# Convolution units in two forms: 256 columns in three passes, or 512 columns with the halves added by VectorE

## The chip, the cores and the metric

One core of one Trainium2 chip runs the whole program in one launch. The metric is the device time of an execution in microseconds. The engines are TensorE (PE, with its weight loads PEld), VectorE (DVE), ScalarE (ACT), GpSimd (POOL) and SyncE (SP, which issues the weight transfers). They run their own instruction streams and wait for one another by semaphores.

## The reference, cut to what matters

Two transformer blocks of two kinds run on 256 tokens of width 1024. The first block has two layers, and each has an FFN, a mixing sublayer, a cross attention and a second FFN. The change touches the mixing sublayer alone, whose first part is this:

```python
def parallel_head_groups(u, cos, sin, w_in, conv_w, ret_log_gamma, a_log, dt_bias, gdn_norm_w, w_out):
    proj = u @ w_in
    rq, rk, rv, rg, qkv, z, a, bl = jnp.split(proj, IN_SPLITS, axis=-1)
    o_ret = retention_group(rq, rk, rv, rg, cos, sin, ret_log_gamma)
    o_gdn = gdn_group(qkv, z, a, bl, conv_w, a_log, dt_bias, gdn_norm_w)
    return jnp.concatenate([o_ret, o_gdn], axis=-1) @ w_out

def gdn_group(qkv, z, a, bl, conv_w, a_log, dt_bias, norm_w):
    qkv = jax.nn.silu(centred_depthwise_conv(qkv, conv_w))
    q, k, v = jnp.split(qkv, 3, axis=-1)
    l2n = lambda t: t * lax.rsqrt(jnp.sum(t * t, axis=-1, keepdims=True) + NORM_EPS)
    q = l2n(q) * GDN_HEAD_DIM ** -0.5
    k = l2n(k)
    g = -jnp.exp(a_log) * jax.nn.softplus(a + dt_bias)
    ...
```

`qkv` has 1536 columns. Retention weighs its scores for each of four heads with a decay, exp of (distance of tokens) x (log gamma of the head and direction).

## The kernel before

**Numbers.** Every weight unit is 128 x 2048 values of fp32, 256 columns of a weight matrix. ScalarE rounds it to a high part (`split`, the tile `whi`), and GpSimd computes the low part (`wlo`, line 401). Activations are kept transposed, also as a high and a low part (`uT`). A product is the sum of three: high by high, high by low, low by high. Four units have high parts at a time (`RING`), five are landed (`LAND`), so ScalarE splits unit n + 4 when unit n is done (`split_to`).

**Two ways of a unit on TensorE.** `proj_T` runs, for each of two column tiles and eight depth steps, the three products one after the other with 256 moving columns (`mm3`, lines 1983 to 1985); both tiles go into one bank of PSUM. `rows_unit`, which the FFN uses, lets the high weights meet the high and the low part of the activations side by side, 512 moving columns (line 2017), and then the low weights meet the high part, 256 columns (line 2023). It uses two banks, one for each tile, and leaves two halves in each that are still to be added: in the FFN ScalarE copies the low half to SBUF, and VectorE adds it to the high half.

**The convolution stage** of each layer (m0 is the layer's first mixing unit). TensorE's order is written out by hand: the pair for retention's values (`first_pair`), units m0+2 and m0+3 (`proj_T` into banks 2 and 3), a narrow product for `a` and `bl`, units m0+4 and m0+5 (banks 4 and 5), a small transpose, units m0+6 and m0+7 (banks 6 and 7). They are called unit j = 0 to 5 of the convolution here. Then come four products with a matrix of ones that sum the squares of q and k over a head (line 2357), the projections of retention's queries and keys (`proj_T(0)`, `proj_T(1)`, `proj_T(6)`, `proj_T(1)`), and between them the gate sums (lines 2420 to 2422, which need `g_ready`) and the running sums (line 2395), whose results come back split in two parts (`run_hi` by ScalarE, `run_lo` by VectorE) to be read by line 2386 in the middle of `proj_T(6)`.

VectorE's order: four decay arguments (lines 1410 to 1413, tiles `dret`), the convolutions of units 0 and 1, a copy of `abT`, those of units 2 and 3, the gate's small steps, units 4 and 5, the normalisation of q and k (line 1504, which needs `l2_scale`), the gate, the rotations. A convolution is eight multiply-adds from PSUM (line 1422); they add to the centre tap that ScalarE has written.

ScalarE's order: four exponentials of the arguments (line 711), and then for each unit a wait for TensorE, two centre taps and one split; behind unit 4's split both `conv_out` (Silu and squares of q, then of k), then unit 5, the logarithms and exponentials for the norms, the softplus of the gate, a swap of halves for the rotation, `conv_out` of v, `run_hi`, and the next swap.

A wait is written `wait_ge(semaphore, count)`. On TensorE `acquire(b, reader)` waits until the last reader of bank b is done, and notes the next one. Since a `Prog` counts for each engine what it has waited for, a count of `conv` is the number of convolutions finished.

Of the kernel before, what the change touches and what calls it, by code (L numbers as in the profile page):

```python
# [19 lines left out]
AF = mybir.ActivationFunctionType  # L20
ALU = mybir.AluOpType
# [3 lines left out]
SEQ = 256  # L25
# [108 lines left out]
def build(nc, a, out):  # L134
    ctx = ExitStack()
    with ctx:
# [70 lines left out]
        def halves(b, i):  # L207

            return psum[:, b:b + 2, i * SEQ:(i + 1) * SEQ]
        gate_low, up_low = h_tok[1].rearrange("p (a b) -> p a b", a=2), h_tok[0].rearrange("p (a b) -> p a b", a=2)  # L210

# [215 lines left out]
        def _(act):  # L427
# [3 lines left out]
            def fn(o, i, f, **k):  # L431
                return act.activation(o, i, f, **k)  # L432
# [220 lines left out]
            for L in range(DEPTH):  # L653
# [54 lines left out]
                tok_out(1, 1)  # L708
                for h in range(HEADS):
                    act.wait_ge(sems["ret_arg"], p.count("ret_arg"))  # L710
                    fn(dret[h], dret[h], AF.Exp).then_inc(sems["ret_decay"], 1)

                def conv_out(g):
# [8 lines left out]
                for j in range(6):  # L722
                    act.wait_ge(sems["unit_done"], m0 + 2 + j + 1)
                    for i in range(2):
                        c = S_CV + 5 * (2 * j + i) + 2
                        r = fn(cout[:, 2 * j + i, :], bank[2 + j][:, i * SEQ:(i + 1) * SEQ], AF.Identity,
                               scale=small[:, c:c + 1])
                    r.then_inc(sems["center_tap"], 1)
                    split_to(m0 + 2 + j + 1)
                    if j == 4:  # L730
                        conv_out(0)
                        conv_out(1)
# [33 lines left out]
                fn(run[0:8, :, :], bank[4][0:8, :].rearrange("p (a b) -> p a b", a=2), AF.Copy).then_inc(sems["run_hi"], 1)  # L766
                swap(1)
                act.wait_ge(sems["cs_cols"], p.count("cs_cols"))
                fn(gat[:, :, 32:40], gat[:, :, 24:32], AF.Exp)
# [378 lines left out]
        def _(dve):  # L1148
# [230 lines left out]
            for L in range(DEPTH):  # L1379
# [28 lines left out]
                rel = cst[:, C_REL:C_REL + 512].rearrange("p (a b) -> p a b", a=2)  # L1408
                for h in range(HEADS):
                    ts(dret[h], rel, 0.0, small[:, S_LG + h:S_LG + h + 1], ALU.max, ALU.mult)  # L1410
                    ts(sw[h % 2], rel, 0.0, small[:, S_LG + 4 + h:S_LG + 5 + h], ALU.min, ALU.mult)
                    dve.drain()
                    tt(dret[h], dret[h], sw[h % 2], ALU.subtract).then_inc(sems["ret_arg"], 1)
                    dve.drain()

                def convolve(j):
                    dve.wait_ge(sems["center_tap"], p.count("center_tap"))
                    for k in (0, 1, 3, 4):
                        n0, n1 = max(0, 2 - k), min(SEQ, SEQ + 2 - k)
                        for i in range(2):  # L1420
                            o = cout[:, 2 * j + i, n0:n1]
                            r = stt(o, bank[2 + j][:, i * SEQ + n0 + k - 2:i * SEQ + n1 + k - 2], cv[:, 2 * j + i, k:k + 1], o,
                                    ALU.mult, ALU.add)
                        if k < 4:
                            dve.drain()
                    r.then_inc(sems["conv"], 1)
# [72 lines left out]
                convolve(4)  # L1499
                convolve(5)  # L1500
                for j in range(4):
                    dve.wait_ge(sems["l2_scale"], p.count("l2_scale"))
                    k = slice(2 * j, 2 * j + 2)
                    stt(cout[:, k, :], cout[:, k, :], float(P) ** -0.5 if j < 2 else 1.0, sq[:, k, :], ALU.mult, ALU.mult)\
                        .then_inc(sems["qk_unit"], 1)
# [462 lines left out]
        def _(pe):  # L1968
# [360 lines left out]
            for L in range(DEPTH):  # L2329
# [4 lines left out]
                first_pair((0, 1), ("tok_out", "tok_out"))  # L2334
                for j in range(2):
                    proj_T(2 + j, "conv", uT)
                pe.wait_ge(sems["ab_lo"], p.count("ab_lo"))
# [5 lines left out]
                r.then_inc(sems["dve_bank0"], 1)  # L2343
                for j in range(2, 4):
                    proj_T(2 + j, "conv", uT)
                acquire(0, "dve")
                for t in range(NT):
                    r = pe.transpose(bank[0][:, t * 16:(t + 1) * 16], abT[0:16, t * P:(t + 1) * P], ident[0:16, 0:16])
                r.then_inc(sems["dve_bank0"], 1)
                for j in range(4, 6):  # L2350
                    proj_T(2 + j, "conv", uT)

                for j in range(4):
                    if j % 2 == 0:
                        pe.wait_ge(sems["squares"], p.count("squares"))
                    acquire(2 + j, "act")
                    pe.matmul(bank[2 + j][:, :], ones, arena[:, 512 * j:512 * (j + 1)], start=True, stop=True)\
                        .then_inc(sems[f"act_bank{2 + j}"], 1)

# [53 lines left out]

                proj_T(0, "rotated", uT)
                proj_T(1, "rotated", uT)
# [591 lines left out]
```

## Time and profile before

| | us |
|---|---|
| median of 3 runs (1920.94 to 1921.07) | 1920.99 |
| the profiled execution | 1921.06 |
| its span, first to last instruction | 1919.3 |
| busy TensorE / GpSimd / ScalarE / VectorE | 1905.6 / 1545.1 / 1083.2 / 723.5 |
| line 2017 (512 columns), 1632 matmuls, busy | 389.0 |
| line 1983 on `uT` and `whi` (256 columns), 768 matmuls, busy | 222.5 |

Matmuls are pipelined: their rows overlap, and the mean of one (390 ns for 512 columns) is longer than the distance between two starts. What a unit costs is therefore read from where one unit starts to where the next one does. Idle time of an engine other than the one that sets the end costs nothing by itself.

### The profile page before, as it was taken

What the parts mean: (1) busy time and instruction counts of PE and PEld (TensorE: products, weight loads), DVE (VectorE), ACT (ScalarE), POOL (GpSimd) and SP (SyncE); (2) the same over time, 40 slices, a digit from 0 to 9 for tenths busy, and PEclk for the clock granted to TensorE, in tenths of its full rate; (3) what the DMA queues carried; (4) which work ended last, traced back from release to release, by engine and by line L of the source; (5) the groups of instructions that cost most, each with busy time, mean ns of one, the idle gap of its engine ahead of it and who ended that gap; (6) DMA issues with size and microseconds to landing.
All of it is one profiled execution on the core that took longest, in us unless ns stands there. A gap on an engine that the chain in (4) does not pass through costs nothing.

```text
span 1919.3 us, 28415 instructions
## 1 busy us (share of the span) xinstructions
PE 1905.6 (99%) x11291; PEld 1682.6 (88%) x11291; DVE 723.5 (38%) x1456; ACT 1083.2 (56%) x1449; POOL 1545.1 (81%) x1228
## 2 busy tenths in 40 slices
PE   9999999999999999999999999999999999999998
PEld 7888989988888888889999888888999998888887
DVE  3332867422311222138574231113677632122112
ACT  6545674456644575456744665446666667545443
POOL 7997886666899799979776759997767787888995
PEclk9999999999999999999999999999999999999999
DMA  8554543153655565545323536555443444545552
GB/s 341 192 195 157 217 151 114 67 177 116 228 182 197 187 234 187 197 176 198 132 89 110 198 111 218 185 189 215 151 158 137 154 154 154 178 177 205 197 182 103
DMA packets 48804, 331.51 MB, mean 173 GB/s; under 512 B 5536, under 2 KB 6432, under 8 KB 10656
## 3 DMA queue, kind: packets, MB, share of 16 engines
q1 hardware_dynamic: 44208, 314.61, 45.0%
q10 hardware_dynamic: 4464, 15.09, 2.3%
q8 instruction: 89, 1.46, 0.3%
q14 instruction: 43, 0.35, 0.1%
HBM read 328.63 MB, written 1.05 MB: 172 GB/s over the span
## 4 chain that ended last, share of the span: by engine, by line
PE 97%; DVE 1%; ACT 1%; issue 0%; DMA 0%; ACTq 0%; DVEq 0%; SPq 0%
PE bank L2017 20%; PE bank L1983 16%; PE bank L1984 16%; PE bank L1985 16%; PE bank L2023 11%; PE bank L2142 2%; PE bank L2166 2%; PE bank L2144 1%; PE bank L2486 1%; PE bank L2502 1%; PE bank L2096 1%; PE bank L2608 1%; PE bank L2587 1%; PE bank L2748 1%; ACT arena L432 1%; PE bank L2156 0%
## 5 line engine op out<-in xcount | busy, mean ns | idle before, releaser
L401 POOL TENSOR_TENSOR wlo<-raw,whi 128x512 fp32r<-128x512 f32 x1180 | 1495.3, 1309 | 317.3 <-ACT whi L432 317.0
L432 ACT ACTIVATE whi<-raw 128x2048 fp32r<-128x2048 f32 (+1 forms) x297 | 565.7, 1906 | 188.3 <-PE bank L1985 156.5
L432 ACT ACTIVATE arena<-bank 128x512 f32<-128x512 f32 (+3 forms) x385 | 208.8, 552 | 436.5 <-PE bank L2023 263.5
L2017 PE MATMUL bank<-uT,whi 128*128 128x512 f32 x1632 | 389.0, 390 | 0.0
L2017 PEld LDWEIGHTS bank<-uT,whi 128*128 128x128 f32 x1632 | 302.7, 188 | 60.6
L1983 PE MATMUL bank<-uT,whi 128*128 128x256 f32 x768 | 222.5, 290 | 0.0
L1984 PE MATMUL bank<-uT,whi 128*128 128x256 f32 x768 | 217.1, 283 | 0.0
L1985 PE MATMUL bank<-uT,wlo 128*128 128x256 f32 x768 | 217.1, 283 | 0.0
L2023 PEld LDWEIGHTS bank<-uT,wlo 128*128 128x128 f32 x1632 | 209.2, 191 | 7.9
L2023 PE MATMUL bank<-uT,wlo 128*128 128x256 f32 x1632 | 211.7, 283 | 0.0
L1983 PE MATMUL bank<-whi,uT 128*128 128x512 f32 (+1 forms) x416 | 160.8, 387 | 0.0
L1985 PE MATMUL bank<-whi,uT 128*128 128x512 f32 (+1 forms) x416 | 158.6, 381 | 0.0
L1984 PE MATMUL bank<-wlo,uT 128*128 128x512 f32 (+1 forms) x416 | 158.6, 381 | 0.0
L1983 PE MATMUL bank<-whi,hT_hi 128*128 128x512 f32 x400 | 157.1, 393 | 0.0
L1984 PE MATMUL bank<-wlo,hT_hi 128*128 128x512 f32 x400 | 156.1, 390 | 0.0
L1985 PE MATMUL bank<-whi,hT_lo 128*128 128x512 f32 x400 | 155.8, 390 | 0.0
L1983 PEld LDWEIGHTS bank<-uT,whi 128*128 128x128 f32 x768 | 147.1, 191 | 2.5 <-issue 2.1
L1984 PEld LDWEIGHTS bank<-uT,whi 128*128 128x128 f32 x768 | 147.1, 192 | 1.7 <-issue 1.4
L1985 PEld LDWEIGHTS bank<-uT,wlo 128*128 128x128 f32 x768 | 147.1, 191 | 0.0
L1304 DVE TENSOR_TENSOR bank<-bank,arena 128x512 f32<-128x512 f32 x45 | 31.5, 699 | 305.8 <-ACT arena L432 305.8
L1315 DVE TENSOR_TENSOR bank<-bank,arena 128x512 f32<-128x512 f32 x45 | 31.4, 699 | 185.0 <-ACT arena L432 185.0
L1985 PEld LDWEIGHTS bank<-whi,uT 128*128 128x128 f32 x416 | 78.2, 188 | 15.2
(329 smaller groups left out, 2714.6 us busy)
## 6 DMA issues: line engine op xcount, KB each, us to landing
raw<-in_w SPq DMA_DIRECT2D x295, 1024.0 KB, 4.8
rows<-in_rows ACTq DMA_DIRECT2D x22, 512.0 KB, 5.0
raw<-in_w SPq DMA_DIRECT2D x4, 512.0 KB, 6.8
arena<-in_mem ACTq DMA_DIRECT2D x2, 1024.0 KB, 10.9
x<-in_x SPq DMA_DIRECT2D x2, 512.0 KB, 5.5
arena<-in_amask ACTq DMA_DIRECT2D x1, 576.0 KB, 6.4
out<-x SPq DMA_DIRECT2D x1, 512.0 KB, 3.1
out<-arena SPq DMA_DIRECT2D x1, 512.0 KB, 2.7
```

What stands on the lines that cost most here:

```text
L401: r = pool.tensor_tensor(wlo[n % LAND][:, k], raw[n % LAND][:, k], whi[n % RING][:, k].bitcast(F32), ALU.subtract)
L432: return act.activation(o, i, f, **k)
L1304: r = tt(gate, gate, gate_low, ALU.add)
L1315: tt(up, up, up_low, ALU.add)
L1983: pe.matmul(o, l[0], r[0], start=start, stop=False)
L1984: pe.matmul(o, l[0], r[1], start=False, stop=False)
L1985: return pe.matmul(o, l[1], r[0], start=False, stop=stop)
L2017: pe.matmul(both, w[0][:, c], parts[:, :, k, :], start=start and k == 0, stop=False)
L2023: r = pe.matmul(o, w[1][:, c], parts[:, 0, k, :], start=False, stop=stop and k == KT - 1)
L2096: r = pe.transpose(bank[b][:, k * P:(k + 1) * P], ub[:, t, f:f + P], ident)
L2142: pe.matmul(bank[b][:, :], u, w[0][:, c], start=half == 0 and k == 0, stop=False)
L2166: r = pe.matmul(bank[b][:, :], uT[1][:, 4 * half + k, t * P:(t + 1) * P], w[0][:, k * 512:(k + 1) * 512], start=False, stop=half == 1 and ...
```

## The change

Units 0 to 3 of the convolution use `rows_unit` (`conv_rows`) with two banks each: 2 and 3, 4 and 5, 6 and 7, and again 2 and 3. ScalarE copies the low halves to a new tile `conv_low`, VectorE adds them to the high halves in PSUM and signals `conv_sum`, and only then do ScalarE's centre taps of that unit run. Units 4 and 5 stay with `proj_T` in banks 6 and 7; ahead of them TensorE waits until three convolutions are done. The sums of squares go from ahead of `proj_T(0)` to between its two column tiles. The fourth decay argument goes from ahead of the convolutions to behind the last of them, with another scratch tile, and its exponential from ahead of the convolutions to behind the second swap.

```diff
--- before.py
+++ after.py
@@ -207,6 +207,13 @@
         def halves(b, i):
 
             return psum[:, b:b + 2, i * SEQ:(i + 1) * SEQ]
+        conv_low = view(2048, 2, SEQ)
+
+        def conv_tile(j, i):
+
+            if j < 4:
+                return bank[(2, 4, 6, 2)[j] + i][:, 0:SEQ]
+            return bank[2 + j][:, i * SEQ:(i + 1) * SEQ]
         gate_low, up_low = h_tok[1].rearrange("p (a b) -> p a b", a=2), h_tok[0].rearrange("p (a b) -> p a b", a=2)
 
         root_rows = view(4096, SEQ)
@@ -706,9 +713,12 @@
                 fn(ab[0], small[:, S_AB:S_AB + P], AF.Copy).then_inc(sems["ab_hi"], 1)
                 tok_out(0, 0)
                 tok_out(1, 1)
-                for h in range(HEADS):
+
+                def ret_decay(h):
                     act.wait_ge(sems["ret_arg"], p.count("ret_arg"))
                     fn(dret[h], dret[h], AF.Exp).then_inc(sems["ret_decay"], 1)
+                for h in range(3):
+                    ret_decay(h)
 
                 def conv_out(g):
 
@@ -721,9 +731,12 @@
                         r.then_inc(sems["v_ready"], 1)
                 for j in range(6):
                     act.wait_ge(sems["unit_done"], m0 + 2 + j + 1)
+                    if j < 4:
+                        fn(conv_low, halves((2, 4, 6, 2)[j], 1), AF.Copy).then_inc(sems["conv_low"], 1)
+                        act.wait_ge(sems["conv_sum"], p.count("conv_sum"))
                     for i in range(2):
                         c = S_CV + 5 * (2 * j + i) + 2
-                        r = fn(cout[:, 2 * j + i, :], bank[2 + j][:, i * SEQ:(i + 1) * SEQ], AF.Identity,
+                        r = fn(cout[:, 2 * j + i, :], conv_tile(j, i), AF.Identity,
                                scale=small[:, c:c + 1])
                     r.then_inc(sems["center_tap"], 1)
                     split_to(m0 + 2 + j + 1)
@@ -765,6 +778,7 @@
                 act.wait_ge(sems["run_raw"], p.count("run_raw"))
                 fn(run[0:8, :, :], bank[4][0:8, :].rearrange("p (a b) -> p a b", a=2), AF.Copy).then_inc(sems["run_hi"], 1)
                 swap(1)
+                ret_decay(3)
                 act.wait_ge(sems["cs_cols"], p.count("cs_cols"))
                 fn(gat[:, :, 32:40], gat[:, :, 24:32], AF.Exp)
                 fn(gat[:, :, 40:48], gat[:, :, 40:48], AF.Exp).then_inc(sems["col_decay"], 1)
@@ -1406,20 +1420,28 @@
                 dve.wait_ge(sems["ab_hi"], p.count("ab_hi"))
                 tt(ab[1], small[:, S_AB:S_AB + P], ab[0].bitcast(F32), ALU.subtract).then_inc(sems["ab_lo"], 1)
                 rel = cst[:, C_REL:C_REL + 512].rearrange("p (a b) -> p a b", a=2)
-                for h in range(HEADS):
+
+                def ret_arg(h):
+                    backward = sw[h % 2] if h < 3 else lowerT[:, 8:12, :].rearrange("p (a b) c -> p a (b c)", a=2)
                     ts(dret[h], rel, 0.0, small[:, S_LG + h:S_LG + h + 1], ALU.max, ALU.mult)
-                    ts(sw[h % 2], rel, 0.0, small[:, S_LG + 4 + h:S_LG + 5 + h], ALU.min, ALU.mult)
+                    ts(backward, rel, 0.0, small[:, S_LG + 4 + h:S_LG + 5 + h], ALU.min, ALU.mult)
                     dve.drain()
-                    tt(dret[h], dret[h], sw[h % 2], ALU.subtract).then_inc(sems["ret_arg"], 1)
+                    tt(dret[h], dret[h], backward, ALU.subtract).then_inc(sems["ret_arg"], 1)
                     dve.drain()
+                for h in range(3):
+                    ret_arg(h)
 
                 def convolve(j):
+                    if j < 4:
+                        dve.wait_ge(sems["conv_low"], p.count("conv_low"))
+                        raw_rows = halves((2, 4, 6, 2)[j], 0)
+                        tt(raw_rows, raw_rows, conv_low, ALU.add).then_inc(sems["conv_sum"], 1)
                     dve.wait_ge(sems["center_tap"], p.count("center_tap"))
                     for k in (0, 1, 3, 4):
                         n0, n1 = max(0, 2 - k), min(SEQ, SEQ + 2 - k)
                         for i in range(2):
                             o = cout[:, 2 * j + i, n0:n1]
-                            r = stt(o, bank[2 + j][:, i * SEQ + n0 + k - 2:i * SEQ + n1 + k - 2], cv[:, 2 * j + i, k:k + 1], o,
+                            r = stt(o, conv_tile(j, i)[:, n0 + k - 2:n1 + k - 2], cv[:, 2 * j + i, k:k + 1], o,
                                     ALU.mult, ALU.add)
                         if k < 4:
                             dve.drain()
@@ -1498,6 +1520,7 @@
                 dve.drain().then_inc(sems["gate_in"], 1)
                 convolve(4)
                 convolve(5)
+                ret_arg(3)
                 for j in range(4):
                     dve.wait_ge(sems["l2_scale"], p.count("l2_scale"))
                     k = slice(2 * j, 2 * j + 2)
@@ -2332,8 +2355,16 @@
                 if L == 0:
                     pe.wait_ge(sems["tables_in"], 48)
                 first_pair((0, 1), ("tok_out", "tok_out"))
-                for j in range(2):
-                    proj_T(2 + j, "conv", uT)
+
+                def conv_rows(b0):
+                    for b in (b0, b0 + 1):
+                        if b in last_reader:
+                            pe.wait_ge(sems[last_reader[b]], p.count(last_reader[b]))
+                            del last_reader[b]
+                    rows_unit(b0)
+                    last_reader[b0] = "conv"
+                conv_rows(2)
+                conv_rows(4)
                 pe.wait_ge(sems["ab_lo"], p.count("ab_lo"))
                 acquire(0, "dve")
                 for k in range(KT):
@@ -2341,21 +2372,25 @@
                     r = mm3(bank[0][0:16, 0:SEQ], (ab[0][:, c], ab[1][:, c]), (uT[0][:, k, :], uT[1][:, k, :]),
                             k == 0, k == KT - 1)
                 r.then_inc(sems["dve_bank0"], 1)
-                for j in range(2, 4):
-                    proj_T(2 + j, "conv", uT)
+                conv_rows(6)
+                conv_rows(2)
                 acquire(0, "dve")
                 for t in range(NT):
                     r = pe.transpose(bank[0][:, t * 16:(t + 1) * 16], abT[0:16, t * P:(t + 1) * P], ident[0:16, 0:16])
                 r.then_inc(sems["dve_bank0"], 1)
+                pe.wait_ge(sems["conv"], p.count("conv", 2))
+                for b in (4, 6):
+                    del last_reader[b]
                 for j in range(4, 6):
                     proj_T(2 + j, "conv", uT)
 
-                for j in range(4):
-                    if j % 2 == 0:
-                        pe.wait_ge(sems["squares"], p.count("squares"))
-                    acquire(2 + j, "act")
-                    pe.matmul(bank[2 + j][:, :], ones, arena[:, 512 * j:512 * (j + 1)], start=True, stop=True)\
-                        .then_inc(sems[f"act_bank{2 + j}"], 1)
+                def square_sums():
+                    for j in range(4):
+                        if j % 2 == 0:
+                            pe.wait_ge(sems["squares"], p.count("squares"))
+                        acquire(2 + j, "act")
+                        pe.matmul(bank[2 + j][:, :], ones, arena[:, 512 * j:512 * (j + 1)], start=True, stop=True)\
+                            .then_inc(sems[f"act_bank{2 + j}"], 1)
 
                 def ret_scores(h):
                     b = (1, 6)[h % 2]
@@ -2411,7 +2446,7 @@
                                       cout[:, (4 if i < 2 else 0) + h, ck], start=True, stop=True)
                     r.then_inc(sems[f"dve_bank{b}"], 1)
 
-                proj_T(0, "rotated", uT)
+                proj_T(0, "rotated", uT, False, square_sums)
                 proj_T(1, "rotated", uT)
                 pe.wait_ge(sems["g_ready"], p.count("g_ready"))
                 acquire(2, "dve")
```

## Rows read from the trace of the kernel before

**Rows 1.** The page, chain that ended last: shares of the span by engine.

```profile
PE 97%; DVE 1%; ACT 1%; issue 0%; DMA 0%; ACTq 0%; DVEq 0%; SPq 0%
```

**Rows 2.** Stretches: length; busy PE, PEld, DVE, ACT, POOL; granted clock; DMA.

```profile
208.66:214.42 5.76, 5.76 (x50) 5.76 (x49) 5.14 (x5) 3.87 (x4) 5.76 (x5) 1.00 0.76 309
...
234.72:240.46 5.74, 5.74 (x50) 5.74 (x49) 5.37 (x13) 2.53 (x3) 5.74 (x5) 1.00 0.51 184
...
161.80:167.36 5.56, 5.56 (x34) 4.91 (x33) 1.40 (x2) 2.89 (x3) 4.64 (x5) 1.00 0.51 189
```

**Rows 3.** Timeline, VectorE: start, us, line, operation, count, [idle before and releaser].

```profile
218.52 1.63 DVE L1413 TENSOR_TENSOR arena<-arena 128x512 f32<-128x512 f32 x1
...
226.14 7.33 DVE L1422 SCALAR_TENSOR_TENSOR arena<-bank,small,arena 128x254 f32<-128x254 f32 x16 [1.43 <-ACT arena L432]
...
233.40 0.40 DVE L1485 COPY arena<-bank 16x256 f32<-16x256 f32 x1
...
233.73 7.32 DVE L1422 SCALAR_TENSOR_TENSOR arena<-bank,small,arena 128x254 f32<-128x254 f32 x16
...
257.27 3.20 DVE L1504 SCALAR_TENSOR_TENSOR arena<-arena 128x512 f32<-128x512 f32 x4 [3.81 <-ACT arena L432]
...
261.04 0.17 DVE L1510 SCALAR_TENSOR_TENSOR gat<-gat,st 128x16 f32<-128x16 f32 x1
...
266.71 0.68 DVE L1515 TENSOR_TENSOR run<-bank,run 8x512 fp32r<-8x512 f32 x1 [2.72 <-ACT run L432]
...
886.13 7.33 DVE L1422 SCALAR_TENSOR_TENSOR arena<-bank,small,arena 128x254 f32<-128x254 f32 x16 [1.42 <-ACT arena L432]
```

**Rows 4.** Timeline of ScalarE, convolution stage and behind it, layer 0.

```profile
220.18 0.63 ACT L432 ACTIVATE arena<-arena 128x512 f32<-128x512 f32 x1 [3.94 <-DVE arena L1413]
...
224.75 0.63 ACT L432 ACTIVATE arena<-arena 128x512 f32<-128x512 f32 x1 [3.93 <-DVE arena L1413]
...
225.29 0.82 ACT L432 ACTIVATE arena<-bank,small 128x256 f32<-128x256 f32 x2
...
226.00 1.91 ACT L432 ACTIVATE whi<-raw 128x2048 fp32r<-128x2048 f32 x1
...
240.77 0.84 ACT L432 ACTIVATE arena<-bank,small 128x256 f32<-128x256 f32 x2 [3.52 <-PE bank L1985]
...
252.82 2.42 ACT L432 ACTIVATE arena<-bank,st 128x512 f32<-128x512 f32 x4
...
266.11 0.57 ACT L432 ACTIVATE run<-bank 8x512 fp32r<-8x512 f32 x1
```

**Rows 5.** Timeline of TensorE: sums of squares, gate sums, reads of `run`.

```profile
246.97 4.05 PE L2357 MATMUL bank<-arena,cst 128*128 128x512 f32 x8 [0.48 <-ACT arena L432]
...
262.37 0.28 PE L2420 MATMUL bank<-gat,cst 128*128 128x4 f32 x2
...
267.65 0.62 PE L2386 MATMUL bank<-run,sel 128*128 128x256 f32 x4
```

**Rows 6.** Timeline of the FFN: low halves copied (ACT) and added (DVE).

```profile
162.00 0.60 ACT L432 ACTIVATE arena<-bank 128x512 f32<-128x512 f32 x1 [1.98 <-PE bank L2023]
...
162.63 0.70 DVE L1304 TENSOR_TENSOR bank<-bank,arena 128x512 f32<-128x512 f32 x1 [7.33 <-ACT arena L432]
```

**Rows 7.** Timeline of GpSimd, convolution stage, layer 0.

```profile
202.47 23.41 POOL L401 TENSOR_TENSOR wlo<-raw,whi 128x512 fp32r<-128x512 f32 x16 [4.12 <-ACT whi L432]
...
227.99 30.13 POOL L401 TENSOR_TENSOR wlo<-raw,whi 128x512 fp32r<-128x512 f32 x24 [2.11 <-ACT whi L432]
```

**Rows 8.** Line 1410, both layers: ns min/median/max, first and last start.

```profile
L1410 DVE TENSOR_SCALAR arena<-cst,small x8: 967/1346/1520, 206.3 to 880.2; 128x512 f32<-128x512 f32 x8
```

**Rows 9.** Timeline of TensorE at the start of the program.

```profile
1.58 4.03 PE L2325 MATMUL bank<-run 128*128 128x512 f32 x9 [1.58 <-DVE st L1329]
...
5.45 1.03 PE L2107 MATMUL bank<-cst,x 128*128 128x128 f32 x8
```

## What the change is expected to do to the time

> **What bounds the kernel now.** I read the page's chain of work that ended last first: 97% of it is TensorE's own matmuls [rows 1]. So the end moves only by what changes in TensorE's sequence: shorter work, or longer waits. Next I read the table of stretches for the two ways of computing a projection unit. A unit of `proj_T` (48 matmuls of 256 moving columns) takes 5.76 and 5.74 us, 0.120 us a matmul; the FFN's `rows_unit` (16 of 512 columns, 16 of 256), which the change adopts, takes 5.56 [rows 2]; the granted clock is 1.00, the level of 2.4 GHz, in all three. Then I followed the convolution stage on each engine. In layer 0 TensorE starts its first convolution unit at 208.66 and the fifth at 234.72 (starts of the two stretches in [rows 2]); layer 1 repeats this 659.99 us later to a few hundredths (886.13 against 226.14 in [rows 3]). So I work out layer 0 and double it.
>
> Two things are to be seen there. VectorE is late: it computes four decay arguments, 4.57 us apart (the exponentials that wait for the third and the fourth start at 220.18 and 224.75, [rows 4]), and begins to convolve only at 226.14, though unit 0 was done at 214.42 [rows 2, 3]. Nobody minds, because every unit has a bank of its own. And ScalarE, from its centre taps of unit 4 at 240.77 to the end of `run_hi` at 266.68, shows no idle time in any of its rows, the first and last of which stand in [rows 4] (a row after idle time ends in a bracket): a continuous chain of 25.9 us through squares, logarithms, softplus and swap.
>
> **The change part by part.**
> *Wider units.* Four units in each layer go from 5.76 to 5.56 us: 0.20 x 4 = 0.8 us less on TensorE.
>
> *Sums of squares moved.* Before, TensorE stands 0.48 us idle ahead of them, and the four products occupy 4.05 us from 246.97 on [rows 5]. Behind the first half of the next projection both groups of squares should be there (worked out below). That saves the 0.5 us, and what the second group's lateness adds inside the 4.05 us: taken as 0.3, an estimate between none and the same 0.5 again. With the units, 1.6 us less in a layer.
>
> *The fourth decay argument moved.* It leaves the front of VectorE's queue (4.57 us) and goes behind the last convolution; its exponential (0.54 us from start to next start, 224.75 to 225.29 in [rows 4]) goes behind the second swap. There VectorE had 3.81 us of idle time ahead of the normalisation [rows 3]; the argument takes 4.6 us, so it eats that.
>
> *Added for each of four units.* ScalarE copies the low halves, then VectorE adds them, then ScalarE's centre taps run, then VectorE convolves. The FFN does the same copy and the same addition on the same shapes: 0.60 us, 0.03 us to the start of the addition, 0.70 us [rows 6]. The centre taps cost 0.85 us from their start to the start of the convolution (225.29 in [rows 4] to 226.14 in [rows 3]); before, they ran ahead while VectorE convolved the previous unit. Now they can't: they need the sum, the sum is queued behind the previous convolution on VectorE, and VectorE waits for them. So VectorE's cycle for a unit goes from 3.63 us (half of 233.40 minus 226.14, [rows 3]) to 3.63 + 0.73 + 0.85 = 5.21 us.
>
> *The new wait.* Units 0 to 3 now take two banks each, in the order 2, 4, 6, 2. The fourth waits for convolution 0; unit 4, `proj_T` into bank 6, waits until three convolutions are done, because unit 2 occupies banks 6 and 7. On TensorE everything is queued behind that wait. When do the two sides arrive?
>
> VectorE: the third argument ends at 218.52 + 1.63 = 220.15 [rows 3]. ScalarE's exponential starts at 220.18, the copy 0.54 later at 220.72 and ends at 221.32 [rows 4]. Addition to 222.05, centre taps from 222.08, convolution 0 from 222.93. Convolution 1 one cycle later, 228.14, to 231.77; the small copy of `abT` takes 0.33 (233.40 to 233.73, [rows 3]); addition and taps 1.58; convolution 2 starts at 233.68 and its last instruction ends 3.71 us later (7.33 for two less the 3.63 of the first): 237.39. The copies don't delay this: after the taps and a split of 1.91 us [rows 4] ScalarE has each ready before VectorE is free.
>
> TensorE: it reached unit 4 at 234.72 before; with four shorter units at 233.92. (The fourth unit's own wait is covered: convolution 0 ends at about 226.6 and TensorE wants its bank near 228.) So TensorE waits 3.5 us, and 0.1 us for the signal, and starts unit 4 at 237.50: **2.78 us later than before**. That is the step on which the forecast rests.
>
> *What is late next.* Unit 4's end releases ScalarE's taps of unit 4, so its continuous chain shifts by the same 2.78 us: squares, `softplus`, swap, `run_hi`. The inputs that it needs on the way come in time: TensorE is at the middle of the next projection at 237.50 + 11.5 + 2.9 = 251.9 (the first squares, there at 246.97 before [rows 5], come at 249.75, the second group an estimated 2 us later, and it is wanted two products later) and has the four sums by about 255.9, while the shifted logarithms, at 252.82 before [rows 4], begin at 255.6 with the first one. VectorE: convolution 5 ends at about 256.1, the moved argument at 260.6, the normalisation 3.2 us later; `g_ready`, at 261.21 before [rows 3], comes near 264.3, when TensorE has just arrived (262.37 + 2.78 - 0.8 = 264.3, [rows 5]). Then `run_lo`: before, VectorE finished it at 267.39 and TensorE read it at 267.65 [rows 3, 5], 0.26 us of slack or a little less. Shifted it is done at 270.17, and TensorE, back to back, would be there at 269.6. So TensorE waits again, about 0.6 us, and reads at 270.25: the saved sums of squares are handed back here. Later stages follow TensorE's pace before as after; the moved exponential falls into idle time of ScalarE.
>
> *GpSimd and the weights.* The splits on ScalarE now stand behind the sums. The first of them starts at 222.8 (taps at 222.08) instead of 226.00 [rows 4], the next ones about 5.2 us apart; GpSimd is through with what came before at 225.88 and then takes 5.0 us a unit (30.13 us for six, [rows 7]). By this the weights of unit 4 are ready near 231 and of unit 5 near 236, wanted at 237.5 and 243.3: hidden. The cover is 6 us; if it went, each unit would be late by what is missing.
>
> **The sum.** 270.25 - 267.65 = +2.6 us in a layer, +5.2 us in two. The profiled execution took 1921.06 us (span 1919.3), 0.07 above the median of 1920.99, so 1921.06 + 5.2 = **1926.3 us**. The unseen pieces: the signal to TensorE (0.05 to 0.3 us) and the cost of a whole-cycle hand-over (0.03 us each in [rows 6]; if 0.1, three cycles add 0.4 us a layer). That gives 1925.5 to 1927.6 for this case.
>
> **The rivals.**
> *The wait vanishes (not slower).* VectorE's decay arguments use two scalar operations; those of the first line took 1.35 us in the median and 1.52 at most, but 0.97 once [rows 8]. At 0.97 instead of 1.52 in all six, three heads would be 3.3 us shorter, convolution 2 would end near 234.1, and the wait would be 0.2 us. Then unit 4 is up to 0.8 us early and the chain of ScalarE with it; the slack of `run_lo` bounds the gain: about -1.1 us a layer, 1918.9 us. It decides from a VectorE that is 3.6 us faster than in my working. Against it: the rows of the three heads that stay are those of before, and GpSimd's work beside them is untouched. The Trainium skill, page "SBUF — State Buffer", section "Who interferes with whom", says that such a VectorE operation and a GpSimd one block each other; that fits 0.97 against 1.52, and gives no reason for the three to change here.
> *The clock falls in the new wait (slower still).* Before, TensorE's longest wait is 1.58 us, ahead of its first matmul [rows 9]; a wait of 3.6 us stands nowhere. From the start it ran nine 512-column matmuls in 3.87 us, 0.43 each (1.58 to 5.45, [rows 9]), the pace of the lower level, 1.2 GHz, where the FFN's wide ones come 0.23 apart (5.56 less 16 of 0.12, over 16): 1.8 us more over that stretch. After each wait this would give 1926.3 + 3.6 = 1929.9 us. The Trainium skill, page "TensorE: Matmul & The Clock Gate", section "HAM oscillation — how this bites in real kernels", says that waits between groups of matmuls can bring the clock down; no stretch before shows that happening after a start.
> *Part of the wait (between).* If ScalarE's and VectorE's hand-overs overlap better than in the rows, so that the cycle is 4.6 us instead of 5.2, convolution 2 ends 1.8 us earlier and the time is near 1922.7.
>
> **How the numbers follow.** Forecast 0.62; wait vanishes 0.18; clock falls 0.10; part of the wait 0.10. A difference of 0.2%, 3.8 us, is about what a measurement of this kernel can tell from no change. The forecast's span lies above 1924.8 nearly whole (0.58 of 0.62), with the clock's 0.10: slower 0.68. Within 0.2% lie the rest of it, the part-wait and most of the vanished wait: 0.28. Faster than 1917.2 needs all of the 1.6 us a layer and more: 0.04. The range leaves out the vanished wait: 1921.0 to 1930.0; the forecast's own is 1925.5 to 1927.6.
>
> **What would show it.** Right: in the profile after, TensorE idle about 3.5 us ahead of unit 4's first matmul, released by VectorE's convolution line, in both layers; convolutions 5.2 us apart; a short wait ahead of the reads of `run`; no wait ahead of the sums of squares; wide units of 5.55 us. Wrong: TensorE back to back into unit 4, decay arguments faster than 4.57 us a head, or a wait for weights in place of the one for the convolution.

## The result, and the profile after the change

| | before | after |
|---|---|---|
| median, us | 1921.07 | 1930.41 (1930.24 to 1931.35) |
| ratio | | 1.0045, interval 1.0031 to 1.0058 |
| the profiled execution, its span | 1921.06, 1919.3 | 1931.35, 1929.6 |

The medians lie 9.3 us apart; the ratio with its interval stands for 6.0 to 11.1 us. The forecast said slower, by 5.2, and its range ended 0.4 us below the measured median. Single executions of the kernel before and of some variants ran about 9 us above their median at a mean granted clock near 0.997 (1930.24 and 1931.28 us beside a median of 1921.07, for one); the only one of them that was profiled has a wait of 5.2 us in another stage, which the profile of the kernel after doesn't show, so the loss there is a different one.

The chain of work that ended last, 97% TensorE's in [rows 1], now runs through the other engines for a part:

```profile
PE 91%; DVE 3%; ACT 3%; DVEq 1%; issue 1%; ACTq 0%; DMA 0%; SPq 0%
```

Where it does so is seen in what TensorE waits for in the kernel after: engine and line, releaser; microseconds in total, times, the longest. The second line is the wait at the start of the program, as in [rows 9].

```profile
PE bank L2006 <- DVE arena L1444: 6.9, 2, 3.5
PE bank L2348 <- DVE st L1343: 1.6, 1, 1.6
PE bank L2421 <- DVE run L1538: 1.3, 2, 0.6
```

The first is the new wait: 3.5 us in each layer, ended by the convolutions (line 1444 after, 1422 before), ahead of the first matmul of unit 4. The third is one of 0.6 us for `run_lo` ahead of the reads of `run`. The wait for the squares, 0.48 us in [rows 5], is gone. All this is as forecast. The timeline of TensorE shows where these stand; the profiled execution began the stage at 209.49 instead of 208.66 [rows 2], so 0.83 us is taken off its times where they are compared with those of before.

```profile
209.49 3.79 PE L2040 MATMUL bank<-uT,whi 128*128 128x512 f32 x16
...
238.31 0.39 PE L2006 MATMUL bank<-uT,whi 128*128 128x256 f32 x1 [3.47 <-DVE arena L1444]
...
254.29 3.60 PE L2392 MATMUL bank<-arena,cst 128*128 128x512 f32 x8
...
272.52 0.73 PE L2421 MATMUL bank<-run,sel 128*128 128x256 f32 x4 [0.64 <-DVE run L1538]
...
902.14 0.58 PE L2006 MATMUL bank<-uT,whi 128*128 128x256 f32 x1 [3.47 <-DVE arena L1444]
...
937.39 0.73 PE L2421 MATMUL bank<-run,sel 128*128 128x256 f32 x4 [0.63 <-DVE run L1538]
```

Unit 4 starts at 238.31 - 0.83 = 237.48; the forecast was 237.50. But the read of `run` in layer 0 comes at 271.69 instead of 270.25, 4.04 us later than before [rows 5]; in layer 1 it comes at 937.39 - 0.83 = 936.56, which is 8.95 us later than in the kernel before:

```profile
927.61 0.62 PE L2386 MATMUL bank<-run,sel 128*128 128x256 f32 x4
```

So unit 4 starts on time, and the loss beyond the forecast lies between its start and the reads. The table of stretches shows it there: length; busy PE, PEld, DVE, ACT, POOL; granted clock; DMA.

```profile
209.49:215.03 5.54, 5.54 (x33) 4.91 (x32) 4.91 (x5) 3.88 (x4) 5.54 (x5) 1.00 0.78 311
...
239.00:242.30 3.30, 3.30 (x18) 3.30 (x17) 2.39 (x6) 2.53 (x3) 3.05 (x3) 0.50 0.03 5
242.30:246.00 3.70, 3.70 (x32) 3.70 (x32) 1.70 (x8) 0.15 (x1) 3.70 (x4) 1.00 0.01 2
...
901.20:907.80 6.60, 5.66 (x26) 5.66 (x27) 5.38 (x15) 2.64 (x3) 6.36 (x6) 0.50 0.23 94
908.00:912.00 4.00, 4.00 (x36) 4.00 (x35) 0.47 (x3) 1.29 (x3) 2.45 (x2) 1.00 0.14 16
```

Compare the count and the length of the second line with those of the third: TensorE is busy all the time in both, with 18 matmuls in 3.30 us against 32 in 3.70. The granted clock is 0.50 there, the lower level of 1.2 GHz, and 1.00 again after it. Such a stretch stands behind the new wait in both layers, in layer 1 twice as long (it begins within the wait). The first line is a wide unit: 5.54 us.

A last, small piece lies in layer 1 alone, in the matmuls of the inversion of the triangular matrices, far behind the change. First the kernel after, then the one before:

```profile
991.01 3.19 PE L2521 MATMUL bank<-inverse,arena 128*128 128x128 f32 x24
994.56 1.13 PE L2521 MATMUL bank<-inverse,arena 128*128 128x128 f32 x8 [0.36 <-issue]
```

```profile
981.12 2.84 PE L2486 MATMUL bank<-inverse,arena 128*128 128x128 f32 x24
984.32 1.13 PE L2486 MATMUL bank<-inverse,arena 128*128 128x128 f32 x8 [0.36 <-issue]
```

The same 24 matmuls take 0.35 us longer from their start to that of the next eight. Neither the trace nor an experiment says why; all seven variants below with wide units show it (3.19 or 3.20 us), and none of the three without them (2.84 to 2.88).

The parts nearly close the sum: 8.95 us up to the reads of `run` in layer 1, and 0.35, are 9.30. The medians differ by 9.34; the two profiled executions differ by 10.29, of which 0.83 arose ahead of the stage, and 9.46 are left.

### The profile page after: what moved, and what is told of

It reads as the page before. It is cut to its first block, busy times and chain, and to the rows that moved or that the text cites. A ratio compares the mean times of both kernels' runs of the same rounds, so it can differ in the third digit from the quotient of the medians.

```text
span 1929.6 us, 28175 instructions
## 1 busy us (share of the span) xinstructions
PE 1908.5 (99%) x11163; PEld 1681.6 (87%) x11163; DVE 727.2 (38%) x1464; ACT 1087.5 (56%) x1457; POOL 1544.0 (80%) x1228
## 4 chain that ended last, share of the span: by engine, by line
PE 91%; DVE 3%; ACT 3%; DVEq 1%; issue 1%; ACTq 0%; DMA 0%; SPq 0%
PE bank L2040 20%; PE bank L2006 15%; PE bank L2007 15%; PE bank L2008 15%; PE bank L2046 11%; PE bank L2165 2%; PE bank L2189 2%; ACT arena L439 1%; PE bank L2521 1%; PE bank L2167 1%; PE bank L2537 1%; PE bank L2119 1%; ACT whi L439 1%; PE bank L2643 1%; DVE arena L1444 1%
## 5 line engine op out<-in xcount | busy, mean ns | idle before, releaser
L439 ACT ACTIVATE arena<-bank 128x512 f32<-128x512 f32 (+4 forms) x393 | 213.8, 553 | 437.4 <-PE bank L2046 263.3
L2040 PE MATMUL bank<-uT,whi 128*128 128x512 f32 x1760 | 419.6, 391 | 0.0
L2040 PEld LDWEIGHTS bank<-uT,whi 128*128 128x128 f32 x1760 | 326.5, 188 | 65.2
L2046 PEld LDWEIGHTS bank<-uT,wlo 128*128 128x128 f32 x1760 | 225.7, 191 | 8.6
L2046 PE MATMUL bank<-uT,wlo 128*128 128x256 f32 x1760 | 228.3, 283 | 0.0
L2006 PE MATMUL bank<-uT,whi 128*128 128x256 f32 x640 | 188.5, 295 | 6.9 <-DVE arena L1444 6.9
L2007 PE MATMUL bank<-uT,whi 128*128 128x256 f32 x640 | 183.2, 286 | 0.0
L2008 PE MATMUL bank<-uT,wlo 128*128 128x256 f32 x640 | 183.0, 286 | 0.0
L2006 PEld LDWEIGHTS bank<-uT,whi 128*128 128x128 f32 x640 | 124.6, 195 | 9.5 <-DVE arena L1444 7.1
L2007 PEld LDWEIGHTS bank<-uT,whi 128*128 128x128 f32 x640 | 124.6, 195 | 1.6 <-issue 1.4
L2008 PEld LDWEIGHTS bank<-uT,wlo 128*128 128x128 f32 x640 | 124.7, 195 | 0.0
```

What stands on the lines that cost most here:

```text
L2006: pe.matmul(o, l[0], r[0], start=start, stop=False)
L2007: pe.matmul(o, l[0], r[1], start=False, stop=False)
L2008: return pe.matmul(o, l[1], r[0], start=False, stop=stop)
L2040: pe.matmul(both, w[0][:, c], parts[:, :, k, :], start=start and k == 0, stop=False)
L2046: r = pe.matmul(o, w[1][:, c], parts[:, 0, k, :], start=False, stop=stop and k == KT - 1)
```

## The experiments

The changed kernel and its variants have one arithmetic; where idle products stand, they are added work whose result nobody reads.

**Is it the clock?** The wait is filled with idle products, so that TensorE has work in it:

```diff
+                pe.wait_ge(sems[last_reader[1]], p.count(last_reader[1]))
+                del last_reader[1]
+                idle_products(14)
                 pe.wait_ge(sems["conv"], p.count("conv", 2))
```

> The changed kernel with 14 products of no use (512 columns, into bank 1) queued on TensorE ahead of the wait for three convolutions; they fill some 3.2 of the 3.5 us. Theory (the clock falls because TensorE stands idle there, and that is what the forecast missed): granted clock 1.00 in both layers, unit 4 starts when it starts now, 2.6 us a layer over the kernel before: 1926.3 us. Rival (the 4 us beyond the forecast come from the chain of ScalarE and VectorE, and the lower clock is covered by it): the clock stays up and the time stays near 1930.4 us.

Measured: 1926.57 us, ratio 1.0023 (1.0012 to 1.0033); the forecast of the unchanged chain was 1926.3. Its timeline of TensorE, and one stretch of the table:

```profile
233.97 3.47 PE L2348 MATMUL bank<-run 128*128 128x512 f32 x14
237.53 0.39 PE L2006 MATMUL bank<-uT,whi 128*128 128x256 f32 x1
...
270.25 0.62 PE L2424 MATMUL bank<-run,sel 128*128 128x256 f32 x3 [0.63 <-DVE run L1538]
...
899.83 0.39 PE L2006 MATMUL bank<-uT,whi 128*128 128x256 f32 x1
...
932.56 0.74 PE L2424 MATMUL bank<-run,sel 128*128 128x256 f32 x4 [0.64 <-DVE run L1538]
```

```profile
237.60:243.00 5.40, 5.40 (x45) 5.40 (x46) 4.19 (x12) 2.64 (x3) 5.22 (x5) 1.00 0.09 36
```

Unit 4 starts no earlier than in the kernel after (237.53; this execution began the stage 0.04 us later than before), since the convolutions are no earlier. But the clock stays at 1.00, and the read of `run` comes at 270.25, 2.56 us later than before; layer 1 adds another 2.35. From the start of unit 4 to the read it takes 32.72 and 32.73 us in the two layers, where the kernel after takes 34.21 and 35.25. So the lower clock cost 1.49 and 2.52 us: the wait itself costs what was forecast, and its being empty costs 4.0 us more in the two profiled executions, 3.8 by the medians.

**Does the wait follow VectorE?** The fourth argument and its exponential go back to the front:

```diff
-                for h in range(3):
+                for h in range(4):
                     ret_arg(h)
...
-                ret_arg(3)
```

> The change with the fourth decay argument and its exponential left at the front, where they were before. Theory: VectorE begins to convolve one head (4.57 us) later, so the wait ahead of unit 4 grows from 3.5 to about 8 us, unit 4 starts near 242.0 in layer 0 and ScalarE's chain with it; reads of run 7.35 us later than before, 14.7 us in two layers, plus the lower clock behind the wait, 1.4 to 3.4 us a layer: 1938.5 to 1942.5 us. Rival (the argument was hidden where it stood, the wait has another origin): about 1930 us as in the changed kernel, with a wait of 3.5 us.

Measured: 1939.28 us, ratio 1.0094 (1.008 to 1.0108). Its timeline of TensorE, and a stretch that begins within the second wait:

```profile
231.42 3.92 PE L2038 MATMUL bank<-uT,whi 128*128 128x512 f32 x16 [3.08 <-DVE arena L1443]
...
242.19 0.58 PE L2004 MATMUL bank<-uT,whi 128*128 128x256 f32 x1 [4.72 <-DVE arena L1443]
```

```profile
240.50:247.00 6.50, 4.81 (x22) 4.81 (x23) 5.30 (x13) 2.81 (x4) 6.24 (x6) 0.50 0.16 64
```

As expected, the waits come to about 8 us (3.08 and 4.72); what had not been foreseen is that there are two of them. The bank of the fourth unit, covered in the kernel after, now comes 3.08 us late too. The start of unit 4 is set by VectorE's queue as the working had it, and the move of the argument is worth 9 us to the changed kernel. In the kernel before, where every unit has its own bank, this move and that of the sums together are worth nothing that the times can tell, as the next experiment shows.

**Are the moves worth anything by themselves?** The kernel before, with the moves of the sums of squares and of the argument, and all six units of 256 columns:

```diff
-                for j in range(4):
-                    if j % 2 == 0:
-                        pe.wait_ge(sems["squares"], p.count("squares"))
-                    acquire(2 + j, "act")
...
-                proj_T(0, "rotated", uT)
+                proj_T(0, "rotated", uT, False, square_sums)
```

> The kernel before with the two moves alone (sums of squares into the middle of the next projection; fourth decay argument and its exponential moved behind), all six units in 256 columns. Theory (ScalarE's chain from the centre taps of unit 4 to the low part of run is not shortened, so TensorE waits there for what it saved): no wait ahead of the sums, about 0.6 us of wait ahead of the read of run, -0.2 us a layer: 1920.7 us. Rival (the moves are worth the 0.8 us of the sums' waits): 1919.5 us.

Measured: 1920.93 us, ratio 0.9997 (0.9984 to 1.001). Its timeline of TensorE:

```profile
249.43 3.60 PE L2380 MATMUL bank<-arena,cst 128*128 128x512 f32 x8
...
267.67 0.73 PE L2409 MATMUL bank<-run,sel 128*128 128x256 f32 x4 [0.64 <-DVE run L1529]
```

The sums run without a pause, 3.60 us where [rows 5] has 4.05 and 0.48 idle ahead. But the read of `run` stands at 267.67, with a wait of 0.64 us in front. This execution began the stage 0.21 us later than the one before, so the read is 0.19 us earlier than before (267.65): of the 0.93 us saved, 0.7 is handed back. That is the step "handed back here", alone on the chip, and the 0.2 us a layer that were expected.

**The wait taken away.** Units 4 and 5 take banks 4 and 5, whose unit 1 is convolved early, and the sums the other four:

```diff
-            return bank[2 + j][:, i * SEQ:(i + 1) * SEQ]
+            return bank[j][:, i * SEQ:(i + 1) * SEQ]
...
-                pe.wait_ge(sems["conv"], p.count("conv", 2))
-                for b in (4, 6):
-                    del last_reader[b]
                 for j in range(4, 6):
-                    proj_T(2 + j, "conv", uT)
+                    proj_T(j, "conv", uT)
...
+                        b = (6, 7, 2, 3)[j]
```

> The changed kernel with units 4 and 5 in banks 4 and 5 instead of 6 and 7, so that unit 4 waits for two convolutions instead of three; the sums of squares go to banks 6, 7, 2 and 3. Theory (the wait for the third convolution, and the clock that falls in it, are the whole loss): no wait ahead of unit 4, granted clock 1.00 throughout, unit 4 starts 0.8 us earlier than in the kernel before, and the read of run waits on VectorE's low part, so about -1.0 us a layer: 1919.1 us. Rival (the sums and the centre taps on the way of VectorE and ScalarE cost by themselves, wherever the bank is): slower than before by 2 us or more, 1923 us or above.

Measured: 1920.93 us, ratio 1.000 (0.9989 to 1.0011): the loss is gone, and the expected gain of 2 us did not come. The profiled execution took 1922.49 us. ScalarE, TensorE, and two stretches of it:

```profile
260.91 0.22 ACT L439 ACTIVATE gat<-gat 128x16 f32<-128x16 f32 x1
```

```profile
261.72 0.39 PE L2453 MATMUL bank<-gat,cst 128*128 128x4 f32 x2 [0.47 <-DVE gat L1533]
```

```profile
261.72:264.50 2.78, 2.78 (x23) 2.42 (x24) 2.09 (x4) 2.73 (x4) 0.14 (x1) 1.00 0.71 242
264.60:267.90 3.30, 3.30 (x18) 3.30 (x17) 0.68 (x1) 3.25 (x5) 3.30 (x3) 0.50 0.25 104
```

TensorE now arrives at the gate sums ahead of the softplus, whose last step on ScalarE ends at 261.13, and waits 0.5 us for `g_ready`. Counted from the start of the stage (0.63 us later here than before), `g_ready` had become only 0.2 us earlier, and TensorE by more than that. And behind this short wait and the narrow matmuls of the gate the clock fell again. To price that, three idle products fill this wait:

```diff
                 proj_T(1, "rotated", uT)
...
+                for _ in range(3):
+                    pe.matmul(bank[7][:, :], run[:, 0, 0:P], run[:, :, :], start=True, stop=True)
                 pe.wait_ge(sems["g_ready"], p.count("g_ready"))
```

> The variant with units 4 and 5 in free banks (1920.93 us), and three idle products of 512 columns into a free bank ahead of the wait for g_ready; they change no result. Theory (the 0.5 us wait ahead of the narrow matmuls brings the clock down in both layers, 1.5 us each): clock 1.00, then run_lo sets the read of run; 1919.4 us. Rival (the narrow matmuls alone do it, or the clock costs nothing there): 1920.9 us or a little more.

Measured: 1921.01 us, ratio 1.0001 (0.9992 to 1.001). One row of TensorE and one stretch:

```profile
267.25 0.73 PE L2419 MATMUL bank<-run,sel 128*128 128x256 f32 x4 [0.64 <-DVE run L1538]
```

```profile
264.00:267.00 3.00, 2.61 (x22) 2.40 (x21) 0.49 (x1) 2.96 (x4) 3.00 (x3) 1.00 0.23 96
```

The clock stays at 1.00, and the time does not move. My 1919.4 was wrong by its own bound: `run_lo` lets TensorE read at 267.25, 0.4 us earlier than before, so two layers give 0.8, and the 0.35 of the inversion takes nearly half of it back; what is left is less than this comparison tells. In the profiled execution of the variant without the filling, where the clock fell, the read came 0.7 us later than here, counted from the start of the stage (268.60 there); the medians don't show this. The mean granted clock was 0.999 or 1.000 in eight of that variant's twelve executions and 0.998 in the profiled one, so in most of them the clock probably did not fall there, and then the read waits for `run_lo` with the filling or without. That is argued from the means and not shown by a trace.

**Down the chain.** On the banks 4 and 5, ScalarE makes `run_hi` ahead of `conv_out` of v:

```diff
                 swap(0)
-                conv_out(2)
                 act.wait_ge(sems["run_raw"], p.count("run_raw"))
...
+                conv_out(2)
                 swap(1)
```

> As with units 4 and 5 in banks 4 and 5, and ScalarE copies the high part of run ahead of the Silu of v (and its table load) instead of behind it. Theory (the read of run is what holds the rest back once the bank is free): the wait ahead of the read of run goes, -1.7 us a layer: 1917.6 us. Rival (another wait on the same chain, the gate's g_ready or the rotations, takes its place at once): 1919.1 us, as without.

Measured: 1919.05 us, ratio 0.9981 (0.9968 to 0.9993). That is 1.9 us less than without this move, so the late `run_hi` held TensorE back; but the theory's 1917.6 was not reached. Its list of waits has none for `run`, where the filled variant has 0.64 us a layer; the one for `g_ready` stays (0.9 us in two layers), and behind it the clock fell in one layer of the profiled execution (0.50 from 264.1 to 265.5), so the rival's next wait on the chain is there too. Next the softplus goes ahead of the norms, on ScalarE, and the gate's steps ahead of the normalisation, on VectorE:

```diff
+                act.wait_ge(sems["gate_in"], p.count("gate_in"))
+                fn(gat[:, :, 8:16], gat[:, :, 8:16], AF.Exp, scale=-1.0)
...
                 for j in range(4):
                     b = (6, 7, 2, 3)[j]
...
-                act.wait_ge(sems["gate_in"], p.count("gate_in"))
```

> The earlier variant with units 4 and 5 in free banks and the early run_hi, and beside it the softplus of the gate ahead of the logarithms of the norms on ScalarE, and the gate's small steps ahead of the normalisation on VectorE. Theory (softplus sets g_ready, the 0.5 us wait for it brings the clock down): no wait for g_ready, granted clock 1.00 in both layers, 1.5 us of lower clock less in one layer and 0.5 us of waiting less in both: 1916.4 to 1917.4 us. Rival (the clock falls because of the narrow matmuls of the gate and running sums themselves, not of the wait): it falls here too, about 1918 to 1920 us.

Measured: 1918.90 us, ratio 0.9988 (0.9979 to 0.9997): 1.5 us above the upper end of what I expected. Its timelines of VectorE and of TensorE, and the stretch behind the gate sums:

```profile
257.86 0.17 DVE L1528 SCALAR_TENSOR_TENSOR gat<-gat,st 128x16 f32<-128x16 f32 x1
...
270.32 0.17 DVE L1546 TENSOR_TENSOR gat<-bank,gat 128x16 f32<-128x16 f32 x1
```

```profile
269.11 1.06 PE L2443 MATMUL bank<-arena 128*128 128x128 f32 x8
270.55 1.16 PE L2443 MATMUL bank<-arena 128*128 128x128 f32 x8 [0.39 <-DVE gat L1546]
```

```profile
263.50:267.00 3.50, 3.50 (x32) 3.50 (x31) 1.04 (x2) 3.45 (x5) 3.21 (x3) 1.00 0.37 152
```

`g_ready` comes at 258.03, TensorE doesn't wait for it, and the clock stays at 1.00 behind the same narrow matmuls: it was the wait together with them, not they alone. But the second group of key products wants the bank of the gate sums, and VectorE reads that bank (270.32) only behind its second rotation. The moves, the early `run_hi` and the early softplus without wide units:

> The kernel before with all six units of 256 columns, the two moves of the change, run_hi ahead of conv_out of v, and softplus first as in the variant above. Theory: the sums of squares' 0.8 us a layer is no longer handed back at the reads of run, so about 1919.3 us, and the same variant with wide units is 1.6 us faster than this one; clock 1.00. Rival (the wide units' gain is not on the path): both the same.

Measured: 1918.95 us, ratio 0.9988 (0.998 to 0.9997). Its key products run through:

```profile
269.88 1.97 PE L2433 MATMUL bank<-arena 128*128 128x128 f32 x16
```

So at this point the rival holds: wide units are worth nothing (1918.90 with them, 1918.95 without), since TensorE comes to the key products 0.77 us earlier and loses most of it there. The last pair moves VectorE's two reads of the gate sums ahead of its second rotation, with wide units and without:

```diff
+                dve.wait_ge(sems["dve_bank2"], p.count("dve_bank2"))
...
+                dve.tensor_copy(gat[:, :, 24:32], bc[:, :, 0:8])
...
                 rotate(1)
-                dve.wait_ge(sems["dve_bank2"], p.count("dve_bank2"))
```

> The variant with wide units, free banks, early run_hi and softplus first (1918.90 us), and VectorE's two reads of the gate sums (0.17 us each) ahead of its second rotation instead of behind it. Theory: the 0.65 us that TensorE loses in each layer ahead of the second group of key products, which wants the bank of the gate sums, is the place where the wide units' gain was handed back; without it 1918.9 - 1.3 = 1917.6 us. Rival (the next chain, ScalarE's swaps and decays, is as late): 1918.9 us.

> The same edit in the variant with all units of 256 columns (1918.95 us). Theory: TensorE came 0.8 us later there and lost nothing at that place, so nothing changes, 1918.9 us, and the wide units are worth 1.3 us in this pair where they were worth nothing in the pair before. Rival (the reads of the gate sums free something else): 0.5 us or more faster than 1918.95.

Measured: 1917.55 us with wide units, ratio 0.9979 (0.9966 to 0.9992), and 1919.06 without, 0.9994 (0.9986 to 1.0003). The rows of VectorE and TensorE with wide units, and TensorE's without; the profiled execution of the first had a wait of 5.2 us in another stage, so only rows of this stage are read from it:

```profile
264.80 0.17 DVE L1542 COPY gat<-bank 128x16 f32<-128x16 f32 x1
265.05 0.17 DVE L1544 TENSOR_TENSOR gat<-bank,gat 128x16 f32<-128x16 f32 x1
```

```profile
269.02 1.95 PE L2443 MATMUL bank<-arena 128*128 128x128 f32 x16
```

```profile
269.99 1.95 PE L2433 MATMUL bank<-arena 128*128 128x128 f32 x16
```

VectorE's reads fall into idle time behind `run_lo`, and the key products run through in both. Now the wide units are worth 1.5 us, near the 0.8 us a layer of the first step; the kernel with them, at 1917.55, is 3.5 us faster than the kernel before and 12.9 faster than the kernel after.

## Why the prediction was right in its sign and short in its size

- **Wide units, 5.56 us.** Right: 5.54. That their 1.6 us is lost on the way: right, and shown from the other side by the last pair.
- **Sums of squares.** Right: 0.45 us less inside and the 0.48 ahead, 0.93 where 0.8 was taken; for the most part (0.7) handed back at the reads of `run`, as the variant with the moves alone shows.
- **VectorE's cycle, 5.21 us.** Right to 0.02: its timeline after shows the addition, the wait for the taps and the convolution in line, one cycle later the next.

```profile
222.16 0.70 DVE L1438 TENSOR_TENSOR bank<-bank,arena 128x512 f32<-128x512 f32 x1 [1.18 <-ACT arena L439]
223.76 3.72 DVE L1444 SCALAR_TENSOR_TENSOR arena<-bank,small,arena 128x254 f32<-128x254 f32 x8 [0.91 <-ACT arena L439]
227.39 0.69 DVE L1438 TENSOR_TENSOR bank<-bank,arena 128x512 f32<-128x512 f32 x1
228.99 3.72 DVE L1444 SCALAR_TENSOR_TENSOR arena<-bank,small,arena 128x254 f32<-128x254 f32 x8 [0.91 <-ACT arena L439]
...
234.54 3.72 DVE L1444 SCALAR_TENSOR_TENSOR arena<-bank,small,arena 128x254 f32<-128x254 f32 x8 [0.91 <-ACT arena L439]
```

  Less 0.83 us, convolution 0 starts at 222.93 (forecast 222.93) and convolution 2 at 233.71 (233.68). So neither rival with a shorter wait came true: the three decay arguments took as long as before, and the cycle is not 4.6 us.
- **The new wait, unit 4 at 237.50.** Right: 237.48. That VectorE sets it, the variant with the argument in front confirms.
- **What is late next.** Right: ScalarE's chain from the centre taps of unit 4 (245.85) to `run_hi` (271.19) lasts 25.34 us, as before (266.11 less 240.77, [rows 4]), and `run_lo` and the read follow it. Where the clock is held up, the read comes at 270.25, as forecast. ScalarE, then VectorE:

```profile
245.85 0.84 ACT L439 ACTIVATE arena<-bank,small 128x256 f32<-128x256 f32 x2 [4.32 <-PE bank L2008]
...
271.19 0.57 ACT L439 ACTIVATE run<-bank 8x512 fp32r<-8x512 f32 x1
```

```profile
258.46 1.02 DVE L1426 TENSOR_SCALAR arena<-cst,small 128x512 f32<-128x512 f32 x1
...
262.71 1.90 DVE L1527 SCALAR_TENSOR_TENSOR arena<-arena 128x512 f32<-128x512 f32 x3
...
271.79 0.68 DVE L1538 TENSOR_TENSOR run<-bank,run 8x512 fp32r<-8x512 f32 x1 [2.72 <-ACT run L439]
```

  The moved argument takes 4.25 us (258.46 to 262.71) and stays hidden, as do GpSimd and the weights: TensorE has no wait for weights in this stage.
- **The term that failed: the granted clock.** The forecast gave the empty wait no cost beyond its length. Here its length was paid for with 2.56 and 2.35 us, and the lower clock behind it took 1.49 and 2.52 us more. The rival of the falling clock had this mechanism and a price near the measured mean (1.8 us a wait; the mean is 2.0), and its 1929.9 is 0.5 us below the result. That closeness is partly luck: the price was the one of the start of the program, and the two layers lie on either side of it. What was wrong is its chance, 0.10, and the reason given for that: no stretch before shows a fall after the start. But no stretch before has such a wait either, so the absence was no evidence. The row that bore on it was the one of the start [rows 9], where TensorE, having stood idle, ran at the lower level. The Trainium skill, page "TensorE: Matmul & The Clock Gate", section "HAM oscillation — how this bites in real kernels", says that a wait between groups of matmuls can bring the clock down; the trace agrees, with 0.50 behind both waits.
- **Not foreseen at all:** the 0.35 us in the inversion of layer 1, which stays unexplained.

## What to carry to other kernels

A new wait on the engine that sets the end can cost more than its length: look for what its clock does behind it, and give that case its weight even where the old kernel never waits so long. A saving on that engine is worth what the other engines' chains let through, so walk down from it to the next wait, and the next; here it took new banks and three reorderings until 1.5 us of it arrived. The price of such a saving is a new order on the engines that are off the path (a copy that stood behind a rotation, a softplus behind the norms).

## What the runs showed of the hardware

- Behind the same wait of 3.47 us the granted clock stayed at 0.50 for the 3.30 us of the stretch read in layer 0 and for the 6.60 us in layer 1; what makes the difference is open.
- A wait of 0.47 us with narrow matmuls (4, 8 and 128 columns) behind it was followed by 0.50 as well, in both layers of one variant's profiled execution and in one layer of another's. The waits of 0.64 us ahead of the reads of `run`, in the midst of matmuls of 256 columns, were not; nor were the same narrow matmuls without a wait.
- Products that compute nothing of use, in the time of the wait of 3.5 us, held the clock at 1.00 behind it: 1926.57 against 1930.41 us.
